# Strassen's seven products for pairs of weight chunks in the feed-forward part of a float32 decoder layer

### What does this kernel compute?

```python
ff = jnp.square(jax.nn.relu(h @ p['w_ff1'])) @ p['w_ff2']
y = layer_norm(DEEPNORM_ALPHA * h + ff, p['ln3_g'], p['ln3_b'])
```

### What was edited?

40 of the 64 chunks, quarters 1 to 3 of FF1 and quarters 1 and 2 of FF2, are taken as 20 pairs. A pair is a 2 x 2 matrix of blocks of 512 x 128 (`e` the chunk, `h` the half of the contraction), and the activations are split into the two halves of the contraction and the two halves of the tokens. Each pair is computed by seven products of 4 contraction blocks x 288 tokens x 3 parts, 84 matmuls, in place of 96. For this VectorE forms four sums of weight blocks per pair in place in `ff_raw` (`sum_first` to `sum_fourth`, 128x512 elements each) and combines the seven banks into four rows of outputs. The mixed rows of activations that the products need are formed once for FF1 (`rows_t`) and, for each pair of quarters 1 and 2 of FF1 (`MIXING`), for the following quarter of FF2 (`t1`, `t2`, `t4` on VectorE, `t3` on GpSimd). The splitting of weights goes by blocks of 128x512 elements instead of 128x1024, seven blocks for each pair and in a ring of eight. A "first" pair is one of FF1, a "second" one of FF2. Quarter 0 of FF1 is as before; quarter 0 of FF2 and quarter 3 of FF2 keep their products and take their weights by blocks.

The diff, cut to the seven products, the weights' blocks and the work of the engines for a pair:

```diff
+PAIRS = 20
+DIRECT = 2 * KB
+TURN = (1, 5, 6, 3, 2, 7, 4)
+LAST_BLOCK = DIRECT + 7 * PAIRS
+BLOCKS = LAST_BLOCK + 2 * KB
+FF_RING = 8
+def block_of(m, k):
+    return DIRECT + 7 * m + TURN.index(k)
+def pair_of_block(b):
+    return (b - DIRECT) // 7, TURN[(b - DIRECT) % 7]
...
+def is_first(m):
+    return m // 4 % 2 == 0
...
+FIRSTS = [m for m in range(PAIRS) if is_first(m)]
+MIXING = [m for m in FIRSTS if m < PAIRS - 4]
...
+    def ff_w(b):
+        if b < LAST_BLOCK + FF_RING:
+            return ff_hi[:, b % FF_RING], ff_lo[:, b % FF_RING]
+        return last_hi[:, b - LAST_BLOCK - FF_RING], last_lo[:, b - LAST_BLOCK - FF_RING]
+    def ff_from(b):
+        if b < DIRECT or b >= LAST_BLOCK:
+            i = b if b < DIRECT else b - LAST_BLOCK
+            r, e, h = (0 if b < DIRECT else 4 + PAIRS) + i // 4, i % 4 // 2, i % 2
+            return ff_raw[:, r % 2, e, h * 4:h * 4 + 4], pair_loaded(r)
+        m, k = pair_of_block(b)
+        e, h = {1: (0, 0), 2: (0, 1), 4: (1, 1), 5: (1, 0), 6: (0, 0), 3: (1, 0), 7: (0, 0)}[k]
+        ready = pair_loaded(m + 4) if k in (1, 2, 4) else (S("sums"), 4 * m + (5, 6, 3, 7).index(k) + 1)
+        return ff_raw[:, m % 2, e, h * 4:h * 4 + 4], ready
+    def block_lo(b):
+        return lo_ready, LATE + POOL_AT["block", b]
+    def pair_bank(m, k):
+        return ps[(block_of(m, k) - DIRECT + 4) % 8][:, 0:HALF]
...
+        for r in range(8 + PAIRS):
+            for e, c in enumerate(loaded_pair(r)):
+                if r == 0:
+                    sp.wait_ge(lo_ready, LATE - 1 + e)
+                elif r == 1:
+                    sp.wait_ge(S("half_done"), 2 * KB + KB + 2)
+                else:
+                    sp.wait_ge(*block_lo(last_block_of(r - 2, e)))
+                sp.dma_start(ff_raw[:, r % 2, e], A["w"][c]).then_inc(raw_loaded[r % 2], 16)
...
-        with pool.Fori(LATE // WIDE, CHUNKS // WIDE) as g:
-            for s in range(WIDE):
-                pool.wait_ge(hi_ready, g * WIDE + s + 1)
-                nc.gpsimd.tensor_tensor(w_lo(s), raw[:, s % RAW], w_hi(s).bitcast(f32), sub).then_inc(lo_ready, 1)
+        def block_rest(b):
+            if b < BLOCKS:
+                pool.wait_ge(hi_ready, LATE + b + 1)
+                nc.gpsimd.tensor_tensor(ff_w(b)[1], ff_from(b)[0], ff_w(b)[0].bitcast(f32), sub).then_inc(lo_ready, 1)
+        for b in range(DIRECT + 8):
+            block_rest(b)
+        for m in range(PAIRS):
+            block_rest(block_of(m, 1) + 8)
+            if m - 1 in MIXING:
+                hi, lo = hid_part("t3", (m - 1) % 4)
+                pool.wait_ge(*hi_at("t3", m - 1))
+                nc.gpsimd.tensor_tensor(lo, new_row(m - 1, "12"), hi.bitcast(f32), sub).then_inc(lo_ready, 1)
+            for k in TURN[1:]:
+                block_rest(block_of(m, k) + 8)
+            if m in MIXING:
+                pool.wait_ge(*new_at("h22", m))
+                nc.gpsimd.tensor_tensor(new_row(m, "12"), new_row(m, "22"), new_row(m, "12"), sub).then_inc(lo_ready, 1)
+        for b in range(LAST_BLOCK + 8, BLOCKS):
+            block_rest(b)
...
+        def operand(m, k, i):
+            if is_first(m):
+                if k in (1, 2):
+                    a = h2[0][0], h2[1][0]
+                    return a[0][:, i + 4 * (k - 1)], a[1][:, i + 4 * (k - 1)]
+                if k == 3:
+                    return h2[0][1][:, 4 + i], h2[1][1][:, 4 + i]
+                t = {5: 0, 6: 1, 7: 2, 4: 3}[k]
+                return rows_t[:, t, 0, i], rows_t[:, t, 1, i]
+            return hid_part({1: "11", 2: "21", 3: "22", 4: "t4", 5: "12", 6: "t2", 7: "t3"}[k], i)
+        def product(m, k):
+            pe.wait_ge(*block_lo(block_of(m, k)))
+            x = block_of(m, k) - DIRECT
+            if x == 0:
+                pe.wait_ge(*at_part("norm", 1, 2 * KB))
+            elif x == 4:
+                pe.wait_ge(S("banks_taken"), KB)
+            elif x >= 8:
+                old, n = pair_of_block(DIRECT + x - 8)
+                if n == 1:
+                    pe.wait_ge(*hi_at("p1", old))
+                else:
+                    last = {5: "v", 6: "u", 3: "c12", 2: "c11", 7: "u7", 4: "c21"} if is_first(old) else \
+                        {5: "v", 6: "u", 3: "r12_3", 2: "r11_2", 7: "r21_7", 4: "r21_4"}
+                    pe.wait_ge(*taken_at(last[n], old))
+            hi, lo = ff_w(block_of(m, k))
+            for i in range(KB // 2):
+                if m == 0 and k in (5, 6, 7, 4):
+                    pe.wait_ge(*lo_at({5: "t1", 6: "t2", 7: "t3", 4: "t4"}[k], -1 - i))
+                if m % 8 == 4:
+                    pe.wait_ge(*((lo_ready, LATE + POOL_AT["lo_t3", m - 4 + i]) if k == 7 else
+                                 lo_at({1: "11", 2: "21", 3: "22", 4: "t4", 5: "t1", 6: "t2"}[k], m - 4 + i)))
+                x_hi, x_lo = operand(m, k, i)
+                for j, (w, x_) in enumerate(((hi, x_hi), (hi, x_lo), (lo, x_hi))):
+                    ins = nc.tensor.matmul(pair_bank(m, k), lhsT=w[:, i], rhs=x_, start=(i == j == 0),
+                                           stop=(i == KB // 2 - 1 and j == 2))
+            ins.then_inc(S("ff_p"), 1)
...
+        for m in range(PAIRS):
+            for k in TURN:
+                product(m, k)
...
+        def hid_hi(m, which, src, made):
+            act.wait_ge(*made)
+            A_(hid_part(which, m % 4)[0], src, ACT.Copy).then_inc(S("hid_hi"), 1)
...
+        def squared_row(m, which):
+            r = new_row(m, which)
+            act.wait_ge(*taken_at("c" + which, m))
+            A_(r, r, ACT.Relu).then_inc(S("hid_hi"), 1)
+            act.wait_ge(*hi_at("relu" + which, m))
+            A_(r, r, ACT.Square).then_inc(S("hid_hi"), 1)
+            hid_hi(m, which, r, hi_at("h" + which, m))
+        def next_hi(m, k):
+            if block_of(m, k) + 8 < BLOCKS:
+                block_hi(block_of(m, k) + 8)
+        for m in range(PAIRS):
+            first, mixes = is_first(m), m in MIXING
+            next_hi(m, 1)
+            keep_first(m)
+            next_hi(m, 5)
+            if m - 1 in MIXING:
+                hid_hi(m - 1, "t4", new_row(m - 1, "22"), new_at("t4", m - 1))
+                hid_hi(m - 1, "t3", new_row(m - 1, "12"), (lo_ready, LATE + POOL_AT["t3", m - 1]))
+            next_hi(m, 6)
+            next_hi(m, 3)
+            if first and not mixes:
+                hid_hi(m, "12", new_row(m, "12"), new_at("h12", m))
+            next_hi(m, 2)
+            if first:
+                squared_row(m, "11")
+            next_hi(m, 7)
+            if mixes:
+                hid_hi(m, "12", new_row(m, "11"), new_at("t1", m))
+            if first:
+                hid_hi(m, "22", new_row(m, "22"), new_at("h22", m))
+            next_hi(m, 4)
+            if mixes:
+                hid_hi(m, "t2", new_row(m, "11"), new_at("t2", m))
+            if first:
+                squared_row(m, "21")
...
-        def hidden(q):
-            for n in range(KB):
-                dve.wait_ge(taken[n % 2], q * KB + (O_FF + n) // 2 + 1)
-                V.tensor_tensor(hs[:, n % 2], ht[:, n % 2], ht[:, n % 2], mul).then_inc(S("hid_sq"), 1)
-                dve.wait_ge(S("hid_sq"), q * KB + n + 1 - KB)
-                dve.wait_ge(S("hid_hi"), q * KB + n + 1)
-                V.tensor_tensor(hid[1][:, n], hs[:, n % 2], hid[0][:, n].bitcast(f32), sub).then_inc(S("hid_lo"), 1)
-
-        def added(q, first=False):
-            for j in range(KB):
-                dve.wait_ge(gemm_done, q * (2 * KB) + C_FF + KB + j + 1 - 2 * KB)
-                for h, half in enumerate(HALVES):
-                    r, bank = res[:, j, half], out_pair(j)[h][:, 0:HALF]
-                    if first:
-                        ins = V.scalar_tensor_tensor(r, r, ALPHA, bank, mul, add)
-                    else:
-                        ins = V.tensor_tensor(r, r, bank, add)
-                ins.then_inc(taken[j % 2], 1)
-
         for p in range(2):
             dve.wait_ge(*at_part("out", p, KB))
-        added(0, True)
-        with dve.Fori(1, QUARTERS - 1) as q:
-            hidden(q)
-            added(q)
-        hidden(QUARTERS - 1)
...
+        def sum_first(m):
+            dve.wait_ge(*pair_loaded(m + 4))
+            TT(half_of(m, 1, 0), half_of(m, 1, 0), half_of(m, 1, 1), add).then_inc(S("sums"), 1)
+        def sum_second(m):
+            dve.wait_ge(*block_lo(block_of(m, 1)))
+            dve.wait_ge(S("sums"), 4 * m + 1)
+            TT(half_of(m, 0, 0), half_of(m, 1, 0), half_of(m, 0, 0), sub).then_inc(S("sums"), 1)
+        def sum_fourth(m):
+            dve.wait_ge(*block_lo(block_of(m, 5)))
+            dve.wait_ge(S("sums"), 4 * m + 2)
+            TT(half_of(m, 1, 0), half_of(m, 0, 1), half_of(m, 0, 0), sub).then_inc(S("sums"), 1)
+        def sum_third(m):
+            dve.wait_ge(*block_lo(block_of(m, 6)))
+            TT(half_of(m, 0, 0), half_of(m, 1, 1), half_of(m, 0, 0), sub).then_inc(S("sums"), 1)
...
+        def squared_up(m, which):
+            r = new_row(m, which)
```

(273 more changed lines are left out.)

41 lines of the change are left out of this document (37 added, 4 removed).

### What does the profiler show before the change?

How to read it: one execution, slowest core, us unless ns; L and a number is a source line. 1 busy time by engine, 2 the same in 40 slices (tenths; PEclk the granted TensorE clock), 3 DMA queues, 4 the chain that set the end, 5 groups by cost and what they waited for, 6 DMA issues and landing times.

```text
span 1142.5 us, 22764 instructions
## 1 busy us (share of the span) xinstructions
PE 1116.3 (98%) x9642; PEld 1068.1 (93%) x9642; DVE 525.6 (46%) x970; ACT 429.6 (38%) x774; POOL 413.5 (36%) x210
## 2 busy tenths in 40 slices
PE   7999999999999999999999999999999999999995
PEld 7998978998999999999998599999999999999995
DVE  5889658763675535766103436431122122112237
ACT  6565314232144522337434426761133133214214
POOL 5433141011132433456642335554334333333302
PEclk9999999999999999999999999999999999999997
DMA  8224423001127222334547552233222222222102
GB/s 244 86 92 138 118 93 118 3 21 38 41 90 85 93 84 74 122 112 145 195 156 256 203 190 90 74 111 111 75 82 85 92 75 77 90 87 80 38 1 83
DMA packets 46863, 115.67 MB, mean 101 GB/s; under 512 B 15536, under 2 KB 18096, under 8 KB 46384
## 3 DMA queue, kind: packets, MB, share of 16 engines
q1 hardware_dynamic: 40880, 109.10, 29.4%
q10 hardware_dynamic: 5888, 5.18, 2.3%
HBM read 103.26 MB, written 7.53 MB: 97 GB/s over the span
## 4 chain that ended last, share of the span: by engine, by line
PE 88%; DVE 4%; ACT 4%; DMA 1%; SPq 1%; POOL 1%; issue 1%; ACTq 0%; DVEq 0%; POOLq 0%
PE bank L606 73%; PE bank L917 3%; PE bank L627 1%; PE bank L689 1%; PE bank L1107 1%; PE bank L1095 1%; PE bank L1077 1%; SPq L455 1%; ACT w_hi L1222 1%; DMA w_raw<-w 1%; ACT bank L1501 1%; PE bank L860 1%; PE bank L1051 1%; PE bank L975 1%; PE bank L974 1%
## 5 line engine op out<-in xcount | busy, mean ns | idle before, releaser
L544 POOL TENSOR_TENSOR w_lo<-w_raw,w_hi 128x1024 fp32r<-128x1024 f32 x68 | 169.1, 2488 | 345.2 <-ACT w_hi L1222 345.2
L606 PE MATMUL bank<-x_hi,w_hi 128*128 128x288 f32 x608 | 184.2, 303 | 0.0
L606 PE MATMUL bank<-x_lo,w_hi 128*128 128x288 f32 x608 | 179.4, 295 | 0.0
L606 PE MATMUL bank<-x_hi,w_lo 128*128 128x288 f32 x608 | 178.8, 294 | 0.0
L1222 ACT ACTIVATE w_hi<-w_raw 128x1024 fp32r<-128x1024 f32 x112 | 118.7, 1059 | 154.0 <-PE bank L606 117.9
L606 PEld LDWEIGHTS bank<-x_hi,w_hi 128*128 128x128 f32 x608 | 113.9, 187 | 5.8 <-issue 4.3
L606 PEld LDWEIGHTS bank<-x_hi,w_lo 128*128 128x128 f32 x608 | 114.4, 188 | 0.0
L606 PEld LDWEIGHTS bank<-x_lo,w_hi 128*128 128x128 f32 x608 | 114.2, 188 | 0.0
L586 POOL TENSOR_TENSOR w_lo<-w_raw,w_hi 128x1024 fp32r<-128x1024 f32 x28 | 67.1, 2397 | 101.3 <-ACT w_hi L1222 101.3
L586 POOL TENSOR_TENSOR w_lo_more<-w_raw,w_hi_more 128x1024 fp32r<-128x1024 f32 x28 | 67.1, 2398 | 100.6 <-ACT w_hi_more L1222 100.6
L606 PE MATMUL bank<-hid_hi,w_hi 128*128 128x288 f32 (+2 forms) x256 | 76.5, 299 | 0.0
(11 more groups left out here) (416 smaller groups left out, 3167.4 us busy)
## 6 DMA issues: line engine op xcount, KB each, us to landing
w_raw<-w SPq DMA_DIRECT2D x148, 512.0 KB, 3.5
kv<-kT SPq DMA_DIRECT2D x16, 512.0 KB, 7.1
kv<-v SPq DMA_DIRECT2D x16, 512.0 KB, 7.5
u<-u SPq DMA_DIRECT2D x32, 105.5 KB, 2.3
xraw<-xT SPq DMA_DIRECT2D x4, 576.0 KB, 7.2
sst<-sdelta SPq DMA_DIRECT2D x4, 512.0 KB, 6.0
sdelta_out<-sst ACTq DMA_DIRECT2D x4, 512.0 KB, 3.0
w_raw_third<-w SPq DMA_DIRECT2D x4, 512.0 KB, 3.5
```

What stands on the lines that cost most here:

```text
L544: nc.gpsimd.tensor_tensor(wlo[:, s], raw[:, s % RAW], whi[:, s].bitcast(f32), sub)\
L606: ins = nc.tensor.matmul(bank[:, 0:b - a], lhsT=w[:, kb], rhs=cols_of(m, kb, a, b), start=(opens and i == 0 and j == 0), stop=(closes and ...
```

### How fast was the old version?

| what | before |
|---|---|
| time, median of 3 runs (us) | 1145.19 |
| the three runs (us) | 1144.67, 1149.43, 1145.19 |
| span of the profiled execution (us) | 1142.5 |
| TensorE matmul busy | 1116.3 us (98%), 9642 matmuls |
| VectorE busy | 525.6 us (46%) |
| ScalarE busy | 429.6 us (38%) |
| GpSimd busy | 413.5 us (36%) |
| chain of waits that ended last | TensorE 88%, VectorE 4%, ScalarE 4% |
| mean granted clock of TensorE | 0.995 |

### Faster or slower?

The edit cost 4.6% of the run time.

The changed kernel takes 1198.51 us (median of 4 runs, 1196.62 to 1200.80); the kernel before, beside it, 1144.93 us. The ratio is 1.0464, 95% interval 1.0440 to 1.0488: 4.6% slower. The profiled execution has a span of 1196.5 us, 54.0 us more than before.

A forecast was written before the change was run, and what follows sets the result against it. TensorE was taken to bound the feed-forward part. Eight mixing pairs at about 13 us, twelve others at about 11.5 and some 5 us at changes gave 247 us in place of 254: 7 saved, 1138 us, range 1116 to 1165.

The forecast's parts named there:

- TensorE bounds the feed-forward part: Feed-forward part: TensorE is busy throughout; a pair falls from 12.7 to 11.1 us if the other engines keep within that.
- VectorE's plain work in a mixing pair: Eight mixing pairs: VectorE's sums, SBUF operations and weight sums come to 9.7 to 10.9 us, with some 25 waits between.
- a milder form: VectorE beside GpSimd: slowed less than the earlier 760 to 1432 ns, giving about 13 us per mixing pair, 11.5 for others.
- the way to a slower kernel: Mixing pairs: GpSimd doubles each VectorE operation on SBUF, 16 to 17 us a pair, about 1160 us; chance of slower 0.37.
- The pairs of FF2: Second pairs: VectorE needs about 7.5 us, so they have some slack, unlike the mixing pairs.
- the twelve pairs outside the mixing: The pairs that are not mixing pairs: about 11.5 us expected for each.
- 31.7 us of matmuls saved: Over 20 pairs 240 matmuls fall away, all on the path that sets the end if other engines keep up.
- the three changes from FF1 to FF2: Where FF1 passes to FF2, TensorE waits for the last rows: some 5 us.

### Why was the prediction wrong?

The change made the kernel 4.6% slower (1198.5 us against 1144.9), where a gain of 7 us was forecast.

- **The main cause, shown by runs.** VectorE's operations with both inputs in SBUF are held up when they begin while a GpSimd operation that reads SBUF is running, and the change gave VectorE many such operations while it kept GpSimd reading for 65 to 80% of the time in a pair. A weight sum of 128x512 takes 0.68 us alone and up to 1.8 us beside GpSimd's subtraction, a row of activations of 128x288 takes 0.46 us alone and up to 1.55. With GpSimd's reads of the weights replaced by fills that kept it busy as long, the kernel took 1141.5 us, 57 us less; with shorter fills 1136.8 us. In both runs VectorE's operations were back at 0.45 and 0.69 us.

- **What was right.** TensorE bounds the feed-forward part as long as the others keep up, a matmul costs 132 ns there, and 84 matmuls would take 11.1 us for a pair: with the reads gone the second pairs took 11.15 us. VectorE's plain work in a mixing pair (a pair of FF1 that also mixes its outputs for the next quarter of FF2), put at 9.7 to 10.9 us, was 9.7 us without the reads. It was also right that GpSimd beside VectorE makes it slower; the traces before had the row for it (a mean of 1432 ns in place of 760).

- **The term that was mis-sized.** This is the step that failed. The prediction expected "a milder form" of that slowdown and put 13 us on a mixing pair and 11.5 us on the others. Measured were 18.25 us for a mixing pair, 12.57 for a second pair (one of FF2) and 14.86 for the last pairs of FF1. The row before was a mean over eight operations: three that met GpSimd at most in its last 0.2 us took 0.76 to 0.82 us, five that met it sooner took 1.54 to 1.97 (below one of each, and the GpSimd operation that the second met). So its factor of 1.9 was too low for one that meets it (in the changed kernel 1.81 / 0.68 = 2.7 for sums, 1.55 / 0.46 = 3.4 for rows), and there 55 of the 80 weight sums met it. Even the way to a slower kernel that the prediction named, a doubling of VectorE's SBUF work with 16 to 17 us for a mixing pair and 1160 us in all, had the right cause and was too small.

```profile
745.61 0.76 DVE L2385 TENSOR_TENSOR hid_lo<-hid_first,hid_hi 128x576 fp32r<-128x576 f32 x1 [14.06 <-ACT hid_first L1666]
...
762.15 1.95 DVE L2385 TENSOR_TENSOR hid_lo<-hid_first,hid_hi 128x576 fp32r<-128x576 f32 x1 [2.19 <-ACT hid_first L1666]
```

```profile
761.08 2.40 POOL L586 TENSOR_TENSOR w_lo_more<-w_raw,w_hi_more 128x1024 fp32r<-128x1024 f32 x1 [1.74 <-ACT w_hi_more L1222]
```

- **The pairs of FF2 were taken for safe.** Their sum of 7.5 us on VectorE against TensorE's 11.1 was worked out without GpSimd. In the changed kernel VectorE is busy 11.85 us in such a pair and needs 12.57 us for it; without the reads it is busy 7.06 us, and TensorE sets the time. So the twelve pairs outside the mixing, which were to bring all of the gain (12 x 1.2 us against 2.4 us lost in the mixing pairs and 5 at the changes from FF1 to FF2), gave nothing.

- **A wait that the sum of busy times can't show.** The prediction compared each engine's busy time with TensorE's. In a mixing pair VectorE is idle another 3.5 us for ScalarE, which in its fixed order first rounds a weight block that waits for VectorE. With two steps of ScalarE moved ahead of that, the kernel took 1188.4 us, 10.1 us less; with GpSimd's reads of the weights gone as well 1122.9 us, which is 14.0 us less than without the reordering. So the order is a second, smaller cause. While GpSimd reads, much of the freed time goes into longer operations (two groups of rows rise from means of 608 and 882 ns to 875 and 1382): of the 3 us of waiting removed from a mixing pair 0.9 us was gained.

- **How the loss adds up.** By TensorE's stages, the 20 pairs took 299.0 us where the same chunks had taken 255.4, and the last quarter of FF2 64.9 us in place of 55.9. With 2.0 us more up to the first pair and 0.7 less behind the last quarter that is the 54.0 us by which the span grew. None of the 31.7 us of matmuls saved reached the end. The 5 us that the prediction put on the three changes from FF1 to FF2, where TensorE waits for the last rows, fell short too: TensorE runs ahead of VectorE and waits there for all that VectorE is late, so the first pair of FF2 took 25.4 us at each of the two changes between pairs. Left open is how the rest divides in the best run (writes only and ScalarE's steps moved), where VectorE still needs 12.50 us for a mixing pair and TensorE waits about 3.3 us at each of those two changes: VectorE's plain work, its waits and GpSimd's two remaining reading operations share it. A version that keeps the weights' low parts and does without GpSimd's reads was not tried.

The Trainium skill has the rule in "SBUF — State Buffer", section "Who interferes with whom": a VectorE instruction with two SBUF inputs contends with a GpSimd instruction that reads SBUF, not with one that only writes it, and the one that comes second is fully blocked. The traces agree: no stretching beside fills (0.69 us), none with a bank as one input (447 ns), and a row that began 0.29 us after GpSimd's subtraction ended 0.32 us after the end of it. Fully is not quite what they show: such a row takes 0.46 us alone, so about 0.14 us of it lay within GpSimd's operation (an estimate from these two numbers).

### What carries over to other kernels?

Work that is moved from a bound engine to one with spare time has to be costed as that engine runs beside its neighbours: for VectorE, count the operations with two SBUF inputs, and add to each the time for which a reading GpSimd operation may still run, here up to 1.1 us on 0.68 us. A mean from a trace in which only some of the operations collide is too low for a schedule in which more of them do: look at the single operations behind it. Where engines run fixed orders, follow the chain around one period (who waits for whom) instead of comparing busy shares, and expect less from removing such a wait where the engine is slowed again in the time it gains (here 10.1 us in place of 14.0).

### What did the runs show of the hardware?

- GpSimd loses time by it too: its subtraction of a 128x512 block takes 1.27 us alone and had a mean of 1.43 us in the changed kernel, with 1.73 us where a weight sum of VectorE had just begun.
- Fills on GpSimd overlap: eight of 128x64 show 150 ns each but are over in 0.75 us together.
- Where TensorE had waited, its granted clock fell to the lower of its two levels, 1.2 GHz. In the last quarter of FF2 it fell during a wait of 3.8 us for VectorE's rows; then 8 matmuls of 128x384 began in 2 us at 0.50, and 13 in 2 us once it was 1.00 again, as the rows below show. By the starts of the matmuls some 85 of the changed kernel's pairs and last quarter ran at the lower level (0.24 us apart instead of 0.13 for 288 columns, 0.32 instead of 0.17 for 384), about 10 us more in sum, an estimate. This comes behind the waits; how much of it reached the end is not shown. In the best run, with the shortest waits, the clock stayed at 1.00 in the feed-forward part.

```profile
1130.00:1132.00 2.00, 2.00 (x8) 2.00 (x7) 0.55 (x1) 1.06 (x3) 2.00 (x3) 0.50 0.49 188
1134.00:1136.00 2.00, 2.00 (x13) 2.00 (x13) 0.00 (x0) 0.63 (x2) 2.00 (x3) 1.00 0.00 0
```
